# A decoder layer's input projection: rows turned unnormalised, the root applied to the products, and three loads asked for in another order

## The chip, the cores and the metric

The kernel runs on one core of one Trainium2 chip. The metric is the device time of one execution in microseconds (us). Five engines matter: TensorE (PE, with PEld for its weight loads), VectorE (DVE), ScalarE (ACT), GpSimd (POOL) and SyncE (SP). SP and POOL issue the transfers that are named here; both run on the core's 16 DMA engines.

## What is computed

One inference step of a hybrid decoder layer on 1024 prompt rows and 8 sample rows of width 1024. What matters here is its front:

```
h    = x * rsqrt(mean(x*x) + 1e-6) * g_mix
proj = h @ w_in                       # 1024 x 1184: 512 pooling | 384 query | 256 key-value | 32 rotary
c_q  = rms_norm(proj[query], g_q_a)   # and ckv = rms_norm(proj[key-value], g_kv_a)
kpe  = rope(proj[rotary])
```

Behind it come attention of the prompt, attention of the samples over 8192 cached positions each, the output projection, and a gated MLP. They make up over nine tenths of the time and are not touched.

## The kernel before, in words

The function `inputs_and_heads` runs the front. Rows are taken in 9 tiles n of 128: `ORDER` puts the 8 sample rows first (n = 0), then the prompt's 8 tiles. `x` has two buffers, used in turn. Products are made in three fp32r passes: each operand is split in a high part (ACT, names ending in `hi`) and the rest (DVE, names ending in `lo`), and TensorE multiplies high by high, high by low and low by high.

The weights `w_in` come as 8 blocks of 128 rows (592 KB each) through a ring of 4 buffers. ACT makes `w_hi` of a block (L331, with the gain `g_mix` as a scale), DVE makes `w_lo` (L496), and only then may SP ask for the block that takes the buffer (L220 waits for `w_lo_done`). This section calls the blocks 0 to 7.

Per tile, before: ACT `stats(n)` squares and sums the row and makes a guess of the root by Ln and Exp (L269 to L271, `gx_done`). DVE `norm_x(n)` refines it by a Newton step and writes the normalised row `xn` (L454 to L458, `xn_done`). PE `x_unit(n, half)` turns `xn` in two halves of 4 transposes (L362, `x_turned`). ACT `hi(n)` (L279) and DVE `lo(n)` (L464) split what was turned. PE `part(n, k)` multiplies block k: 9 matmuls in 3 passes (L395). ACT `latents(n)` sums the squares of the query and key-value products, guesses their roots (L287 to L291) and copies the pooling part out (L296, `u_out`). DVE `latents(n)` refines the roots and scales the products (L472 to L482) and copies the rotary part out (L487, `kpe_out`). POOL rotates that (L534 to L539, `roped`), and SP stores it and asks for the next tile of x. PE turns the three results (`post_unit`, L383), and ACT `kept(n)` keeps them (L305 to L315).

The order on each engine is written out by hand. PE works tiles 0 and 1 together while the weights arrive: part(0,0), part(0,1), part(0,2), part(0,3), part(1,0), part(0,4), part(1,1), and so on, since `LAG` is 3. A part of tile 0 or 1 waits for its block's `w_lo_done`. From tile 2 on, PE waits before a tile for the `kpe_out` and `u_out` of two tiles before. POOL waits for `w_lo_done` 2 and then asks for the two gains, spread over all partitions, and the two rotary tables.

Behind tile 8, `Heads` begins: PE `project(pe, 0)`, then the last tile's post_units; ACT `weights_hi` and `squares(0)`, and behind them `kept` of tile 8.

Of the kernel before, what the change touches and what calls it, by code (L numbers as in the profile page):

```python
# [12 lines left out]
ALU = mybir.AluOpType  # L13
ACT = mybir.ActivationFunctionType
# [3 lines left out]
P = 128  # L18
D = 1024
# [6 lines left out]
NT = SEQ // P + 1  # L26
PT = NT - 1
PW = D // 2
# [5 lines left out]
RQ = 384  # L34
# [90 lines left out]
def inputs_and_heads(nc, io, keep):  # L125
# [9 lines left out]
    with ExitStack() as stack:  # L135
# [5 lines left out]
        w_lo = c.sb("w_lo", [P, DC, INW], F32R)  # L141
        eps = c.sb("eps", [P, 1])

        x, xn = (keep.room[:, n * D:(n + 2) * D].rearrange("p (b d) -> p b d", b=2) for n in (0, 2))
        junk = keep.room[:, 4 * D:5 * D]
        g_mix = c.sb("gain_x", [P, DC])
        hT_hi = c.sb("hT_hi", [P, 2, DC, P], F32R)
# [14 lines left out]
        gl = c.sb("gl", [P, NT, 2])  # L162
        tl = c.sb("tl", [P, NT, 2])
        rl = c.sb("rl", [P, NT, 2])
        tr = c.ps("tr", [P, 2, 512])
        out = c.ps("out", [P, 2, 3, 512])
        state = keep.room[0:NB * HIST, 5 * D:5 * D + PW]
# [6 lines left out]
        eps_set = c.sem("eps_set")  # L174
        pad_set = c.sem("pad_set")
        w_hi_done, w_lo_done = c.sem("w_hi_done"), c.sem("w_lo_done")
        ssx_done, gx_done, xn_done = c.sem("ssx_done"), c.sem("gx_done"), c.sem("xn_done")
        act_step, dve_step, pool_step = c.sem("act_step"), c.sem("dve_step"), c.sem("pool_step")
        x_turned, u_turned, q_turned, kv_turned = (c.sem("x_turned"), c.sem("u_turned"), c.sem("q_turned"),
                                                   c.sem("kv_turned"))  # L180
# [18 lines left out]
        @block.sync  # L199
        def _(sp):  # L200
            def load_x(n):
                i = ORDER[n]
                if n >= 2:
                    sp.wait_ge(xn_done, n - 1)
                if i < PT:
                    sp.dma_start(x[:, n % 2, :], x_rows[i]).then_inc(x_in[n % 2], 16)
                else:
                    sp.wait_ge(pad_set, 1)
                    sp.dma_start(x[0:NB, n % 2, :], io["x_sample"].rearrange("b s d -> (b s) d"))\
                      .then_inc(x_in[n % 2], 16)  # L210

            load_x(1)
            load_x(0)
            sp.dma_start(keep.ident[:], io["ident"]).then_inc(ident_in, 16)
            for k in range(WB):
                sp.dma_start(w_raw[k], io["w_in"][0, k * P:(k + 1) * P, :]).then_inc(w_in[k], 16)
            load_x(2)
            for k in range(WB, DC):
                sp.wait_ge(w_lo_done, k - WB + 1)
                sp.dma_start(w_raw[k % WB], io["w_in"][0, k * P:(k + 1) * P, :]).then_inc(w_in[k % WB], 16)  # L220

            load_x(3)
            sp.dma_start(state, io["state_pool"][0].rearrange("b r c -> (b r) c")).then_inc(state_in, 16)
            for t, name in ((keep.w_uk, "w_uk"), (keep.w_uv, "w_uv")):
                sp.dma_start(t[:], io[name][0].rearrange("(c p) h d -> p c (h d)", p=P)).then_inc(w_kv_in, 16)

            sp.dma_start(io["new_pool_sample"][0, :, 0:HIST - 1, :], io["state_pool"][0, :, 1:HIST, :])\
              .then_inc(copied, 16)
            sp.dma_start(io["new_conv_sample"][0, :, 0, :], io["state_conv"][0, :, 1, :]).then_inc(copied, 16)
            for n, i in enumerate(ORDER):  # L230
                if n >= 2 and n + 2 < NT:
                    load_x(n + 2)
                if n == 2:
                    heads.load_queries(sp)
                if n == NT - 1:
                    heads.sync(sp)
                rows = P if i < PT else NB
                dst = (lambda name, w: io[f"new_{name}_prompt"][0, 0, i * P:(i + 1) * P, :] if i < PT
                       else io[f"new_{name}_sample"][0, :, 0, :])
                sp.wait_ge(ckv_normed, n + 1)  # L240
                sp.dma_start(dst("ckv", RK), ckv_nat[0:rows, n % 2, :]).then_inc(stored_kv[n % 2], 16)
                if i >= PT - 1:
                    sp.wait_ge(u_out, n + 1)
                    if i < PT:
                        sp.dma_start(io["new_pool_prompt"][0, 0, :, :], u_nat[P - HIST:P, n % 2, :])\
                          .then_inc(stored_u, 16)
                    else:
                        sp.dma_start(io["new_pool_sample"][0, :, HIST - 1, :], u_nat[0:NB, n % 2, :])\
                          .then_inc(stored_u, 16)
                sp.wait_ge(roped, n + 1)  # L250
                sp.dma_start(dst("kpe", DR), keep.kpe[0:rows, i, :]).then_inc(stored_pe, 16)
            sp.wait_ge(stored_kv[0], 16 * ((NT + 1) // 2))
            sp.wait_ge(stored_kv[1], 16 * (NT // 2))
            sp.wait_ge(stored_pe, 16 * NT)
            sp.wait_ge(stored_u, 32)
            sp.wait_ge(copied, 32)
            sp.wait_ge(w_kv_in, 32)

        @block.scalar
        def _(act):  # L260
# [22 lines left out]
            def latents(n):  # L283

                act.wait_ge(projected, n + 1)
                b = n % 2
                step(nc.scalar.activation(junk[:, 0:RQ], out[:, b, 1, 0:RQ], ACT.Square, accum_out=ssl[:, n, 0:1]))  # L287
                step(nc.scalar.activation(junk[:, 0:RK], out[:, b, 2, 0:RK], ACT.Square, accum_out=ssl[:, n, 1:2]))
                step(nc.scalar.activation(lnl[:, n, 0:1], ssl[:, n, 0:1], ACT.Ln, bias=eps[:], scale=1.0 / RQ))
                step(nc.scalar.activation(lnl[:, n, 1:2], ssl[:, n, 1:2], ACT.Ln, bias=eps[:], scale=1.0 / RK))  # L290
                nc.scalar.activation(gl[:, n, :], lnl[:, n, :], ACT.Exp, scale=-0.5).then_inc(gl_done, 1)  # L291
                if n >= 2:
                    act.wait_ge(u_turned, n - 1)
                if n == 2:
                    act.wait_ge(stored_u, 16)
                nc.scalar.activation(u_nat[:, b, :], out[:, b, 0, 0:PW], ACT.Copy).then_inc(u_out, 1)  # L296

            def kept(n):

# [22 lines left out]
                                     .rearrange("p g (b r) -> p g b r", r=HIST), ACT.Copy).then_inc(state_kept, 1)  # L322

            act.wait_ge(eps_set, 1)
            stats(0)
            stats(1)
            hi(0)
            act.wait_ge(gain_in, 16)
            for k in range(DC):
                act.wait_ge(w_in[k % WB], 16 * (k // WB + 1))  # L330
                nc.scalar.activation(w_hi[:, k, :], w_raw[k % WB], ACT.Copy, scale=g_mix[:, k:k + 1]).then_inc(w_hi_done, 1)  # L331
                if k == 0:
                    hi(1)
                if k == 4:
                    stats(2)
            hi(2)
# [16 lines left out]
        def _(pe):  # L353
            pe.wait_ge(ident_in, 16)

            def x_unit(n, half):
                if half == 0:
                    pe.wait_ge(xn_done, n + 1)
                free(half)
                for j in range(4):  # L360
                    k = 4 * half + j
                    last = nc.tensor.transpose(tr[:, half, j * P:(j + 1) * P], xn[:, n % 2, k * P:(k + 1) * P],  # L362
                                               keep.ident[:])
                last.then_inc(x_turned, 1)
                user[half] = (lo_done, 2 * n + half + 1)
# [78 lines left out]
        def _(dve):  # L444
# [2 lines left out]
            nc.vector.memset(eps[:], EPS).then_inc(eps_set, 1)  # L447
            nc.vector.memset(keep.uT[:, :, 0:HIST], 0.0)

            def norm_x(n):  # L450

                at = slice(n, n + 1)
                dve.wait_ge(gx_done, n + 1)
                step(nc.vector.tensor_scalar(tx[:, at], ssx[:, at], 1.0 / D, EPS, ALU.mult, ALU.add))  # L454
                step(newton_rsqrt(nc.vector, step, rx[:, at], tx[:, at], gx[:, at], lnx[:, at]))
                if n >= 2:
                    dve.wait_ge(x_turned, 2 * n - 2)
                nc.vector.tensor_scalar(xn[:, n % 2, :], x[:, n % 2, :], rx[:, at], None, ALU.mult).then_inc(xn_done, 1)  # L458

            def lo(n):  # L460

# [7 lines left out]
            def latents(n):  # L469
                b = n % 2  # L470
                dve.wait_ge(u_out, n + 1)
                step(nc.vector.tensor_scalar(tl[:, n, 0:1], ssl[:, n, 0:1], 1.0 / RQ, EPS, ALU.mult, ALU.add))  # L472
                step(nc.vector.tensor_scalar(tl[:, n, 1:2], ssl[:, n, 1:2], 1.0 / RK, EPS, ALU.mult, ALU.add))
                step(newton_rsqrt(nc.vector, step, rl[:, n, :], tl[:, n, :], gl[:, n, :], lnl[:, n, :]))
                if n >= 1:
                    dve.wait_ge(q_turned, n)
                nc.vector.scalar_tensor_tensor(out=cq_nat[:], in0=out[:, b, 1, 0:RQ], scalar=rl[:, n, 0:1],
# [6 lines left out]
                dve.wait_ge(cq_normed, n + 1)  # L484
                if n >= 1:
                    dve.wait_ge(roped, n)
                nc.vector.tensor_copy(kpe_raw[:], out[:, b, 2, RK:RK + DR]).then_inc(kpe_out, 1)  # L487

            norm_x(0)
            norm_x(1)  # L490
            lo(0)
            dve.wait_ge(gain_in, 16)
            for k in range(DC):
# [4 lines left out]
                                               op1=ALU.subtract).then_inc(w_lo_done, 1)  # L498
                if k == 0:
                    lo(1)  # L500
                if k == 4:
                    norm_x(2)
            dve.wait_ge(const_in, 16 * 4)
            lo(2)
            latents(0)
            norm_x(3)
            latents(1)
            for n in range(2, NT):
                if n + 1 < NT:
                    lo(n + 1)  # L510
                if n + 2 < NT:
                    norm_x(n + 2)
                latents(n)
            heads.vector(dve)

# [2269 lines left out]
```

## Time and profile before

| | |
|---|---|
| median of 3 runs | 2344.34 us (2342.59 to 2346.95) |
| profiled execution | 2341.02 us |
| its span, first to last instruction | 2339.2 us |
| mean granted TensorE clock | 0.974 of full |
| PE busy | 2221.9 us, 95% of the span |
| DVE, ACT, POOL busy | 1432.4, 957.0, 351.0 us |

The span is that of one execution. A timeline row gives start, duration, engine, line, operation, what is written and what is read, how many were merged, and in brackets how long the engine stood idle before it and what ended that.

### The profile page before, as it was taken

The numbers are of one execution on the slowest core, as the hardware profiler recorded it, in microseconds if no ns is written. First come the engines' busy times: TensorE is split into PE (matmuls) and PEld (weight loads), VectorE is DVE, ScalarE is ACT, GpSimd is POOL, SyncE is SP. The second block draws the span as 40 slices with busy tenths as digits, with TensorE's granted clock in tenths as the row PEclk, the third lists the DMA queues.
The fourth block names the chain that finished last, engine by engine and source line by source line (L and its number), as shares of the span: only waits on it lengthen the run. The fifth ranks groups of instructions, "written<-read, shape, count | busy, mean of one in ns | idle before, by whom it ended". The sixth has DMA issues, their size and how long they took to land.

```text
span 2339.2 us, 34070 instructions
## 1 busy us (share of the span) xinstructions
PE 2221.9 (95%) x12929; PEld 1864.7 (80%) x12929; DVE 1432.4 (61%) x2682; ACT 957.0 (41%) x1829; POOL 351.0 (15%) x447
## 2 busy tenths in 40 slices
PE   8998899699899998989898999999999999999999
PEld 7977566588687777868686877879999999978776
DVE  4348776376566665756565666657676676744445
ACT  4445565355354444535454555331111111133333
POOL 2027201401211202121212103200000000000000
PEclk9999999799999999999999999999999999999999
DMA  5200100610301204040404003331111111133443
GB/s 167 61 17 1 58 24 10 276 41 6 149 19 59 104 6 162 5 162 6 162 6 171 10 28 127 101 94 45 45 50 49 45 45 45 36 137 126 163 160 137
DMA packets 94626, 182.16 MB, mean 78 GB/s; under 512 B 9264, under 2 KB 64384, under 8 KB 86127
## 3 DMA queue, kind: packets, MB, share of 16 engines
q1 hardware_dynamic: 78781, 95.48, 12.8%
q0 software_dynamic: 15712, 84.92, 9.6%
q8 instruction: 82, 1.34, 0.2%
q14 instruction: 51, 0.42, 0.1%
HBM read 166.34 MB, written 14.35 MB: 77 GB/s over the span
## 4 chain that ended last, share of the span: by engine, by line
PE 74%; another core or an unknown queue 3%; DVE 2%; issue 2%; ACT 1%; DMA 0%; POOL 0%; SPq 0%; DVEq 0%; ACTq 0%; POOLq 0%
PE ca_banks L1662 29%; PE ca_banks L2296 21%; PE ca_banks L2565 10%; PE ca_banks L1638 4%; PE ca_banks L1743 4%; PE ca_banks L1690 3%; PE ca_banks L1678 1%; PE ca_banks L1670 1%; PE ca_banks L2543 0%; DVE ca_cells L2140 0%; DVE ca_lo L2025 0%; PE ca_banks L1774 0%; DVE ca_room L2403 0%; DVE ca_down_lo L2600 0%
## 5 line engine op out<-in xcount | busy, mean ns | idle before, releaser
L1662 PE MATMUL ca_banks<-cache_w_hi,ca_hi 128*128 128x512 f32 x1024 | 434.1, 424 | 60.8 <-DVE ca_cells L2138 37.2
L1934 ACT ACTIVATE ca_banks<-ca_banks 128x512 f32<-128x512 f32 x512 | 297.3, 582 | 401.0 <-PE ca_banks L1662 258.1
L1662 PE MATMUL ca_banks<-cache_w_hi,ca_lo 128*128 128x512 f32 x1024 | 409.4, 400 | 0.0
L1662 PE MATMUL ca_banks<-cache_w_lo,ca_hi 128*128 128x512 f32 x1024 | 409.3, 400 | 0.0
L2140 DVE TENSOR_REDUCE ca_cells<-ca_banks 128x8 f32<-128x512 f32 x512 | 348.3, 681 | 0.0
L1662 PEld LDWEIGHTS ca_banks<-cache_w_hi,ca_hi 128*128 128x128 f32 x1024 | 196.8, 192 | 103.7 <-issue 52.3
L2025 DVE TENSOR_TENSOR ca_lo<-ca_banks,ca_hi 128x512 fp32r<-128x512 f32 x256 | 175.8, 687 | 121.2 <-ACT ca_hi L1834 88.8
L2138 DVE TENSOR_TENSOR ca_cells<-ca_banks,attn_coef 128x8 f32<-128x8 f32 x512 | 84.5, 165 | 256.4 <-ACT ca_banks L1934 206.9
L1662 PEld LDWEIGHTS ca_banks<-cache_w_hi,ca_lo 128*128 128x128 f32 x1024 | 197.4, 193 | 46.6
L1662 PEld LDWEIGHTS ca_banks<-cache_w_lo,ca_hi 128*128 128x128 f32 x1024 | 198.1, 193 | 32.9
L1834 ACT ACTIVATE ca_hi<-ca_banks 128x512 fp32r<-128x512 f32 x256 | 152.6, 596 | 113.7 <-PE ca_banks L1638 74.6
L2403 DVE RECIPROCAL ca_room<-ca_room 128x1032 f32<-128x1032 f32 x22 | 145.3, 6603 | 0.8
L2565 PE MATMUL ca_banks<-ca_down_hi,ca_g_hi 128*128 128x512 f32 x352 | 114.1, 405 | 5.5 <-DVE ca_g_lo L2603 5.2
L2600 DVE TENSOR_TENSOR ca_down_lo<-ca_down_raw,ca_down_hi 128x1024 fp32r<-128x1024 f32 x44 | 53.9, 1225 | 99.3 <-ACT ca_down_hi L2590 99.3
L2296 PE MATMUL ca_banks<-mlp_h_hi,ca_gate_hi 128*128 128x344 f32 x528 | 113.4, 321 | 0.6 <-DVE mlp_h_lo L2103 0.6
L2296 PE MATMUL ca_banks<-mlp_h_lo,ca_gate_hi 128*128 128x344 f32 x528 | 113.3, 320 | 0.0
L2341 ACT ACTIVATE ca_room<-ca_banks 128x1032 f32<-128x1032 f32 x22 | 22.8, 1035 | 219.9 <-PE ca_banks L2296 219.9
L2296 PE MATMUL ca_banks<-mlp_h_hi,ca_gate_lo 128*128 128x344 f32 x528 | 112.7, 319 | 0.0
L2296 PE MATMUL ca_banks<-mlp_h_hi,ca_up_hi 128*128 128x344 f32 x528 | 112.2, 321 | 0.0
L2296 PE MATMUL ca_banks<-mlp_h_lo,ca_up_hi 128*128 128x344 f32 x528 | 111.6, 319 | 0.0
L2296 PE MATMUL ca_banks<-mlp_h_hi,ca_up_lo 128*128 128x344 f32 x528 | 111.5, 319 | 0.0
L2565 PE MATMUL ca_banks<-ca_down_lo,ca_g_hi 128*128 128x512 f32 x352 | 110.5, 395 | 0.0
(404 smaller groups left out, 4042.4 us busy)
## 6 DMA issues: line engine op xcount, KB each, us to landing
ca_down_raw<-in_w_down SPq DMA_DIRECT2D x44, 512.0 KB, 3.3
keep_w_uv<-in_w_gate SPq DMA_DIRECT2D x22, 512.0 KB, 3.9
ca_up_raw<-in_w_up SPq DMA_DIRECT2D x22, 512.0 KB, 3.6
keep_ctx<-in_w_down SPq DMA_DIRECT2D x22, 512.0 KB, 3.6
late_room<-in_x_prompt SPq DMA_DIRECT2D x8, 512.0 KB, 4.0
ca_m<-mixed_scratch SPq DMA_DIRECT2D x8, 512.0 KB
ca_w_raw<-in_w_o SPq DMA_DIRECT2D x16, 256.0 KB, 2.6
ca_x<-in_x_prompt SPq DMA_DIRECT2D x8, 512.0 KB, 4.3
```

The lines of the kernel that those rows point to most:

```text
L1638: last = nc.tensor.transpose(TT[:, n % 2, (2 * t + ck) * P:(2 * t + ck + 1) * P], src, keep.ident[:])
L1662: last = nc.tensor.matmul(KK[:, t, :], x[:, n % 2, t, ck, :], w[:, par, ck, :], start=(m == 0), stop=(m == 5))
L1690: last = nc.tensor.matmul(CT[q * 32:q * 32 + NH, 0:RK], probs[:, t, :], v, start=(t < 4), stop=(t >= TILES - 3))
L1743: last = nc.tensor.matmul(OUT[0:n, a, g, :], h[:, k, 0:n], w[:, k, g * 512:(g + 1) * 512], start=(k == 4 * a and q == 0), stop=(k == 4 * a ...
L1834: nc.scalar.activation(hi[:, n % 2], TT[:, n % 2, :].rearrange("p (t c k) -> p t c k", t=2, c=2), ACT.Copy).then_inc(hi_done, 1)
L1934: nc.scalar.activation(SQ[:, t, :], KK[:, t, :], ACT.Square).then_inc(squared, 1)
L2025: nc.vector.tensor_tensor(lo[:, n % 2], TT[:, n % 2, :].rearrange("p (t c k) -> p t c k", t=2, c=2), hi[:, n % 2].bitcast(F32), ALU.subtra ...
L2138: nc.vector.tensor_tensor(raw[:, par, 2 * n + t, :], KK[:, t, :].rearrange("p (h d) -> p h d", d=DN)[:, :, 0], keep.coef[:, b, :], ALU.mul ...
L2140: nc.vector.tensor_reduce(ss[:, par, 2 * n + t, :], SQ[:, t, :].rearrange("p (h d) -> p h d", d=DN), AX.X, ALU.add).then_inc(summed, 1)
L2296: ins = nc.tensor.matmul(GU[kind][:, j, :], w[kind][:, k, :], h[:, k, j * F3:(j + 1) * F3], start=(k == 0 and n == 0), stop=(k == DC - 1 a ...
L2403: link(nc.vector.reciprocal(sig, sig))
L2565: last = nc.tensor.matmul(self.OUT[t][:, h, :], g[b][:, t * P:(t + 1) * P], w[b][:, h * 512:(h + 1) * 512], start=(f == 0 and k == 0), sto ...
```

## The change

Nine edits, all in `inputs_and_heads`:

1. PE turns the raw `x`; `norm_x` and the buffer `xn` are gone. `x_unit` waits for the transfer of x itself, and load_x(n) for n >= 2 waits until tile n - 2 is turned and its squares are summed.
2. DVE `root_x(n)` makes the root `rx` and, new, `r2`: rx squared over 384 and over 256.
3. ACT's two Ln of `latents` take `r2` as a scale read from memory, behind a new wait for `root_done`.
4. ACT's copy of the pooling part takes `rx` as its scale.
5. DVE's two means of `latents` take `r2`; the first is no longer waited for by itself.
6. DVE multiplies the latents' root by `rx`, one more small step.
7. DVE's copy of the rotary part becomes a product with `rx`.
8. ACT does stats(0) and stats(1) behind blocks 1 and 2 and not ahead of everything; DVE does root_x(0) to root_x(2) behind blocks 2 to 4.
9. SP asks for the identity, tile 1 of x, weight block 0, the sample rows, then blocks 1 to 3.

```diff
             def load_x(n):
                 i = ORDER[n]
                 if n >= 2:
-                    sp.wait_ge(xn_done, n - 1)
+                    sp.wait_ge(x_turned, 2 * n - 2)
+                    sp.wait_ge(gx_done, n - 1)
...
+            sp.dma_start(keep.ident[:], io["ident"]).then_inc(ident_in, 16)
             load_x(1)
+            sp.dma_start(w_raw[0], io["w_in"][0, 0:P, :]).then_inc(w_in[0], 16)
             load_x(0)
-            sp.dma_start(keep.ident[:], io["ident"]).then_inc(ident_in, 16)
-            for k in range(WB):
+            for k in range(1, WB):
                 sp.dma_start(w_raw[k], io["w_in"][0, k * P:(k + 1) * P, :]).then_inc(w_in[k], 16)
             load_x(2)
...
-                step(nc.scalar.activation(lnl[:, n, 0:1], ssl[:, n, 0:1], ACT.Ln, bias=eps[:], scale=1.0 / RQ))
-                step(nc.scalar.activation(lnl[:, n, 1:2], ssl[:, n, 1:2], ACT.Ln, bias=eps[:], scale=1.0 / RK))
+                act.wait_ge(root_done, n + 1)
+                step(nc.scalar.activation(lnl[:, n, 0:1], ssl[:, n, 0:1], ACT.Ln, bias=eps[:], scale=r2[:, n, 0:1]))
+                step(nc.scalar.activation(lnl[:, n, 1:2], ssl[:, n, 1:2], ACT.Ln, bias=eps[:], scale=r2[:, n, 1:2]))
...
-                nc.scalar.activation(u_nat[:, b, :], out[:, b, 0, 0:PW], ACT.Copy).then_inc(u_out, 1)
+                nc.scalar.activation(u_nat[:, b, :], out[:, b, 0, 0:PW], ACT.Copy, scale=rx[:, n:n + 1]).then_inc(u_out, 1)
...
             act.wait_ge(eps_set, 1)
-            stats(0)
-            stats(1)
             hi(0)
...
                 if k == 0:
                     hi(1)
+                if 1 <= k <= 2:
+                    stats(k - 1)
                 if k == 4:
                     stats(2)
...
                 if half == 0:
-                    pe.wait_ge(xn_done, n + 1)
+                    pe.wait_ge(x_in[n % 2], 16 * (n // 2 + 1))
+                    if n == 0:
+                        pe.wait_ge(pad_set, 1)
...
-            def norm_x(n):
+            def root_x(n):
 
                 at = slice(n, n + 1)
                 dve.wait_ge(gx_done, n + 1)
                 step(nc.vector.tensor_scalar(tx[:, at], ssx[:, at], 1.0 / D, EPS, ALU.mult, ALU.add))
                 step(newton_rsqrt(nc.vector, step, rx[:, at], tx[:, at], gx[:, at], lnx[:, at]))
-                if n >= 2:
-                    dve.wait_ge(x_turned, 2 * n - 2)
-                nc.vector.tensor_scalar(xn[:, n % 2, :], x[:, n % 2, :], rx[:, at], None, ALU.mult).then_inc(xn_done, 1)
+                step(nc.vector.tensor_tensor(tx[:, at], rx[:, at], rx[:, at], ALU.mult))
+                nc.vector.tensor_scalar(r2[:, n, 0:1], tx[:, at], 1.0 / RQ, None, ALU.mult)
+                nc.vector.tensor_scalar(r2[:, n, 1:2], tx[:, at], 1.0 / RK, None, ALU.mult).then_inc(root_done, 1)
...
-                step(nc.vector.tensor_scalar(tl[:, n, 0:1], ssl[:, n, 0:1], 1.0 / RQ, EPS, ALU.mult, ALU.add))
-                step(nc.vector.tensor_scalar(tl[:, n, 1:2], ssl[:, n, 1:2], 1.0 / RK, EPS, ALU.mult, ALU.add))
+                nc.vector.tensor_scalar(tl[:, n, 0:1], ssl[:, n, 0:1], r2[:, n, 0:1], EPS, ALU.mult, ALU.add)
+                step(nc.vector.tensor_scalar(tl[:, n, 1:2], ssl[:, n, 1:2], r2[:, n, 1:2], EPS, ALU.mult, ALU.add))
                 step(newton_rsqrt(nc.vector, step, rl[:, n, :], tl[:, n, :], gl[:, n, :], lnl[:, n, :]))
+                step(nc.vector.tensor_scalar(rl[:, n, :], rl[:, n, :], rx[:, n:n + 1], None, ALU.mult))
...
-                nc.vector.tensor_copy(kpe_raw[:], out[:, b, 2, RK:RK + DR]).then_inc(kpe_out, 1)
-
-            norm_x(0)
-            norm_x(1)
+                nc.vector.tensor_scalar(kpe_raw[:], out[:, b, 2, RK:RK + DR], rx[:, n:n + 1], None, ALU.mult)\
+                  .then_inc(kpe_out, 1)
+
             lo(0)
...
-                if k == 4:
-                    norm_x(2)
+                if 2 <= k <= 4:
+                    root_x(k - 2)
```

## Rows read from the trace of the kernel before

**Rows 1.** The page, part 1: busy time of the engines.
```profile
PE 2221.9 (95%) x12929; PEld 1864.7 (80%) x12929; DVE 1432.4 (61%) x2682; ACT 957.0 (41%) x1829; POOL 351.0 (15%) x447
```

**Rows 2.** Timeline of PE, 9 to 25 us.
```profile
9.03 1.94 PE L362 MATMUL in_tr<-keep_ident,late_room 128*128 128x128 f32 x8 [9.03 <-DVE late_room L458]
...
14.38 1.35 PE L395 MATMUL in_out<-in_w_hi,in_hT_hi 128*128 128x512 f32 x3 [0.83 <-DVE in_w_lo L496]
...
20.87 0.71 PE L395 MATMUL in_out<-in_w_hi,in_hT_hi 128*128 128x512 f32 x3
...
24.12 0.70 PE L395 MATMUL in_out<-in_w_hi,in_hT_hi 128*128 128x512 f32 x3
```

**Rows 3.** Timeline of SP: when transfers are issued.
```profile
0.76 0.39 SPq L206 DMA_DIRECT2D late_room<-in_x_prompt  x1
...
2.39 0.36 SPq L214 DMA_DIRECT2D keep_ident<-in_ident  x1
2.79 1.38 SPq L216 DMA_DIRECT2D in_w_raw<-in_w_in  x3
...
8.91 0.33 SPq L206 DMA_DIRECT2D late_room<-in_x_prompt  x1
14.36 4.25 SPq L220 DMA_DIRECT2D in_w_raw<-in_w_in  x3
```

**Rows 4.** Issue to landing (last number, us): tile 1; blocks 0, 4, 6.
```profile
late_room<-in_x_prompt SPq DMA_DIRECT2D x1, 512.0 KB, 4.4
...
in_w_raw<-in_w_in SPq DMA_DIRECT2D x1, 592.0 KB, 6.3
...
in_w_raw<-in_w_in SPq DMA_DIRECT2D x1, 592.0 KB, 3.6
...
in_w_raw<-in_w_in SPq DMA_DIRECT2D x1, 592.0 KB, 8.0
```

**Rows 5.** Timeline of ACT, 5 to 28 us.
```profile
5.42 1.06 ACT L269 ACTIVATE late_room<-late_room 128x1024 f32<-128x1024 f32 x1 [3.39 <-DMA late_room<-in_x_sample]
...
7.04 1.04 ACT L269 ACTIVATE late_room<-late_room 128x1024 f32<-128x1024 f32 x1
...
14.09 2.44 ACT L331 ACTIVATE in_w_hi<-in_w_raw,in_gain_x 128x1184 fp32r<-128x1184 f32 x2
...
26.33 1.28 ACT L331 ACTIVATE in_w_hi<-in_w_raw,in_gain_x 128x1184 fp32r<-128x1184 f32 x1 [4.24 <-DMA in_w_raw<-in_w_in]
```

**Rows 6.** Timeline of DVE, 18 to 29 us.
```profile
18.16 1.45 DVE L496 SCALAR_TENSOR_TENSOR in_w_lo<-keep_ctx,in_gain_x,in_w_hi 128x1184 fp32r<-128x1184 f32 x1
...
20.95 0.15 DVE L454 TENSOR_SCALAR in_tx<-in_ssx 128x1 f32<-128x1 f32 x1
...
21.91 0.75 DVE L458 TENSOR_SCALAR late_room<-late_room,in_rx 128x1024 f32<-128x1024 f32 x1
...
27.65 1.45 DVE L496 SCALAR_TENSOR_TENSOR in_w_lo<-in_w_raw,in_gain_x,in_w_hi 128x1184 fp32r<-128x1184 f32 x1 [3.62 <-ACT in_w_hi L331]
```

**Rows 7.** Stretches: length, engines' busy us, granted clock, DMA share, GB/s.
```profile
20.00:23.00 3.00, 3.00 (x18) 2.76 (x17) 2.83 (x8) 2.03 (x5) 0.00 (x0) 1.00 1.04 142
23.00:28.00 5.00, 5.00 (x30) 4.61 (x29) 1.38 (x2) 1.28 (x1) 0.00 (x0) 1.00 0.99 369
...
160.00:164.00 4.00, 3.71 (x13) 3.25 (x14) 3.76 (x11) 1.86 (x6) 0.00 (x0) 0.64 0.00 0
```

**Rows 8.** Timeline of PE: its three later waits in the front.
```profile
43.50 0.80 PE L395 MATMUL in_out<-in_w_hi,in_hT_hi 128*128 128x512 f32 x3 [0.48 <-DVE in_kpe_raw L487]
...
60.16 0.41 PE L383 MATMUL in_tr<-keep_ident,in_ckv_nat 128*128 128x128 f32 x2 [0.75 <-ACT mid_uT L305]
...
160.29 0.41 PE L383 MATMUL in_tr<-keep_ident,in_ckv_nat 128*128 128x128 f32 x2 [4.32 <-ACT mid_uT L305]
```

**Rows 9.** Two ACT copies by line (ns min/median/max), with and without a scale from memory.
```profile
L828 ACT ACTIVATE late_room<-in_tr,hd_gqk_col x16: 666/670/682, 172.8 to 237.5; 96x512 f32<-96x512 f32 x16
...
L824 ACT ACTIVATE mid_kT<-in_tr x16: 584/592/594, 170.5 to 235.4; 96x512 f32<-96x512 f32 x16
```

More of the change, by code:

```diff
@@ L142, in inputs_and_heads @@
         eps = c.sb("eps", [P, 1])
-        x, xn = (keep.room[:, n * D:(n + 2) * D].rearrange("p (b d) -> p b d", b=2) for n in (0, 2))
+        x = keep.room[:, 0:2 * D].rearrange("p (b d) -> p b d", b=2)
         junk = keep.room[:, 4 * D:5 * D]
@@ L164, in inputs_and_heads @@
         rl = c.sb("rl", [P, NT, 2])
+        r2 = c.sb("r2", [P, NT, 2])
         tr = c.ps("tr", [P, 2, 512])
@@ L176, in inputs_and_heads @@
         w_hi_done, w_lo_done = c.sem("w_hi_done"), c.sem("w_lo_done")
-        ssx_done, gx_done, xn_done = c.sem("ssx_done"), c.sem("gx_done"), c.sem("xn_done")
+        gx_done, root_done = c.sem("gx_done"), c.sem("root_done")
         act_step, dve_step, pool_step = c.sem("act_step"), c.sem("dve_step"), c.sem("pool_step")
@@ L361, in x_unit @@
                     k = 4 * half + j
-                    last = nc.tensor.transpose(tr[:, half, j * P:(j + 1) * P], xn[:, n % 2, k * P:(k + 1) * P],
+                    last = nc.tensor.transpose(tr[:, half, j * P:(j + 1) * P], x[:, n % 2, k * P:(k + 1) * P],
                                                keep.ident[:])
@@ L505, in _ @@
             latents(0)
-            norm_x(3)
+            root_x(3)
             latents(1)
@@ L511, in _ @@
                 if n + 2 < NT:
-                    norm_x(n + 2)
+                    root_x(n + 2)
                 latents(n)
```

## The prediction

> **What bounds the kernel now.** I read the page first. PE is busy 95% of the span [rows 1], so what the change can move is PE idle time, and it can only move it in the front, whose last instruction lies near 160 us. A microsecond gained or lost there goes through to the end, since everything behind is a chain of semaphores on PE.
>
> Next the timeline of PE in the first 25 us [rows 2]. PE's first transpose starts at 9.03, behind DVE's write of the normalised row. Its first product starts at 14.38, behind `w_lo` of block 0. From 17.5 to 43 us PE runs without a gap; part(0,3) starts at 20.87 and part(0,4) at 24.12, so a part takes (24.12 - 20.87)/2 = 1.63 us. Hence the start only counts if PE does not have to wait again for a later block.
>
> Then SP's timeline, the landings, and the timelines of ACT and DVE [rows 3 to 6], to see how far blocks are ahead of PE. Block 3 is through DVE at 18.16 + 1.45 = 19.61, which is 1.26 before part(0,3). Block 6 is through at 27.65 + 1.45 = 29.10, and part(0,6) starts four parts after part(0,4), at 30.62: 1.5 us ahead. The reader is to see that the cover is thin: PE can come at most 1.3 us earlier before it waits for weights, and a block that comes later eats it.
>
> Last, PE's later waits [rows 8]: 0.48 us for `kpe_out` before tile 2, 0.75 us at 60, and 4.32 us at the end, for the copy of the last tile.
>
> **The change part by part.**
>
> *Start.* The stats and norm ahead of the first transpose go. PE now waits for the identity and the sample rows, which stand behind tile 1 and block 0 in SP's queue. Ahead of the sample's end lie 64 + 512 + 592 + 32 = 1200 KB, the same as up to the end of block 0 before. That one was issued at 2.79 and landed 6.3 later, at 9.1 [rows 3, 4]; now it is issued at about 0.76 + 2 x 0.4 = 1.56, that is 1.2 earlier. So the sample lands about 7.9. From below: tile 1 alone lands at 0.76 + 4.4 = 5.2 [rows 3, 4], and block 0 needs 592 KB at the 369 GB/s of a full stretch [rows 7], 1.6 us more: 6.8. From above: nothing gained from the earlier issue, 9.1. I take 7.9, call it T; before, T was 9.03. The first product follows at T + (14.38 - 9.03) = 13.25, 1.1 us earlier.
>
> *Stats among the blocks.* The two stats cost ACT (7.04 - 5.42) = 1.62 us each [rows 5] and now stand between blocks 1, 2 and 3. Before, ACT ended blocks 1 and 2 at 14.09 + 2.44 = 16.53 and block 3 at 17.70. Counted from T, block 3 ends at T + 8.67 + 3.24 = 19.8. DVE gets block 2 at T + 7.5 + 1.62 = 17.0 and is through at 18.5. Then it does root_x(0): 8 small operations at (21.91 - 20.95)/5 = 0.19 each [rows 6], 1.55 us, to 20.05. Then block 3, to 21.5. Part(0,3) starts at 21.55 and not at 20.87: **0.7 us later**. The 1.1 us of the start are gone. With T at 6.8 the same sum gives 0.4 earlier, with T at 9.1 it gives 1.9 later.
>
> *Tile 2 ahead of block 4.* Before, tile 2 was asked for at 8.91 and block 4 at 14.36, alone on the queue: it landed in 3.6 us [rows 3, 4]. Now load_x(2) waits for `gx_done` 1, the end of stats(0). That is at T + 6.3 + 1.7 = 15.9, and blocks 4 to 7 are queued on SP behind it. Block 4 is issued at 16.3, behind 512 KB. Alone it would land at 19.9; behind tile 2 (1.4 us at 369 GB/s) at 21.3. POOL's gains and tables are asked for after `w_lo_done` 2, at 15.8 to 18, and share the DMA engines. What they do shows in block 6 before, which took 8.0 us and not 3.6 and left ACT idle for 4.24 [rows 4, 5]; in 20 to 23 us all DMA engines are busy at only 142 GB/s [rows 7]. If block 4 meets all of that, it lands at 16.3 + 8.0 + 1.4 = 25.7. I take the middle, 23.2 to 23.5, say 23.2, since in the trace the loss sits some 3 us behind POOL's first request, which is 19 to 22 here, while tile 2 and block 4 are under way. From landing to the end of DVE's part takes 29.10 - 26.33 = 2.77 us: 26.0. Part(0,4) is due at 21.55 + 3.25 = 24.8. So PE waits **1.15 us** (0 at best, 3.7 at worst).
>
> The Trainium skill (DMA: Bandwidth & Descriptors, Queues, rings and completion order) says that each DMA engine serves queues with work in turn, a packet at a time, so the slow transfers of POOL's queue do hold up SP's. By equal turns alone an estimate for block 4 would be twice its 1.6 us of traffic: landing near 22.9, a wait of 0.9 us, next to my 1.15.
>
> *Behind it.* Block 5: stats(2) still stands after block 4 on ACT, so DVE is through with it near 29.2; due is 26.0 + 3.25 = 29.25. Just covered. Block 6 is asked for at 18.6 (before 18.3), block 7 at 21.6; they land by 27.5 and 29, due through DVE at 32.5 and 36. Covered. Tile 2 is turned at 34 and later: covered. Tile 3 waits for nothing new.
>
> *Scales from memory.* Per tile ACT has three more operands from memory. A copy with one takes 670 ns against 592 without [rows 9], so 0.08 each, 0.25 in all. Below is nothing (the Ln already reads eps from memory), above 0.1 each. DVE gets one more dependent step, 0.19, and saves a dependent pitch of about 0.1; root_x sheds the 0.75 us pass and adds three small ones, off the path. So `u_out` and `kpe_out` come 0.35 us later per tile. This is hidden in tiles 1 to 7, where PE asks for them a whole tile (13 us of products) later. It is not hidden before tile 2, where PE already waits 0.48 [rows 8]: **+0.35**. And not at the end, where the last tile's `latents` runs ACT, DVE, POOL, ACT, then PE's 4.32 us wait [rows 8]: **+0.35**. The 0.75 us at 60 hangs on a load that is asked for after tile 1's rotary store, which moves with PE: no change. The new wait for `root_done` is over a tile early. The pass that DVE loses covers nothing.
>
> *Sum.* 0.7 + 1.15 + 0.35 + 0.35 = 2.55 us on the profiled execution's 2341.02: 2343.6. Its span is 1.8 us shorter than its time, and both shift alike. That execution lies 3.3 us under the median of the runs shown, so the forecast beside the median is 2344.34 + 2.55 = 2346.9 us, or 0.11% slower, which is inside the 0.2% (4.7 us) that a measurement of this kernel can tell.
>
> **The rivals.**
>
> *A. The early start is kept (0.27).* T is near 6.8 and block 4 comes by 21.3, since the gains pass when the queue is empty. Then part(0,3) is 0.4 early, nothing waits at block 4, and 0.7 goes for the scales: +0.3; with T at the 5.4 at which the sample lands now [rows 5] it is -1.1. Time 2343.2 to 2344.7, no change either. For it: SP issues block 0 1.2 us earlier. Against it: ACT's two stats stand in any case between blocks 1 and 3.
>
> *B. Slower beyond 0.2% (0.14).* The place is block 4. It lands at 25.7, as block 6 did before, with POOL's tables on the engines. PE waits 3.7 us at part(0,4). Behind the 4.32 us wait before, the granted clock of 160 to 164 us is 0.64 of full [rows 7], between its levels of 1.2 and 2.4 GHz; that is 0.36 x 4 = 1.4 us lost. Then 0.7 + 3.7 + 1.4 + 0.7 = 6.5: 2350.8 us. It decides from a wait of 3.3 us on, so a landing after 25.4 or so, less if the clock falls too. For it: block 6's row. Against it: block 4 stands ahead of blocks 5 to 7 in the ring.
>
> *C. Faster beyond 0.2% (0.02).* That needs 4.7 us, and the start holds 1.1 to 3.6 us of PE's time between its old and its earliest possible first transpose, of which the blocks' cover lets 1.3 through.
>
> **How the numbers follow.** The forecast, +1 to +4.7 us, has 0.57; A 0.27; B 0.14; C 0.02. Same is forecast plus A, 0.84; slower 0.14; faster 0.02. The likeliest gives 2346.9. The range reaches down to A with its best start (2343.2) and the 1.8 us by which the lowest of the runs shown lies below their median, 2341.5, and up to B, 2351.
>
> **What would show it.** First transpose near 7.9 and first product near 13.2; part(0,3) near 21.5 behind `w_lo` of block 3; a wait of about 1 us at part(0,4) with ACT released by the transfer of block 4; 0.8 us and not 0.48 before tile 2; 4.6 and not 4.32 at the end. The prediction is wrong if block 4 lands before 21.5 (A) or after 25 (B), or if PE's pace stays at half through the new gaps, which costs 1.4 us for each such stretch.

## The result, and the profile after

The changed kernel takes 2349.87 us (median of 42 runs, 2342.54 to 2359.62) and the one before 2345.30 us (42 runs, 2340.39 to 2355.90). The ratio is 1.0021, 95% interval 1.0013 to 1.0028: **about 4.6 us or 0.2% slower**. The interval leaves out 1, so the change does cost time, though little. The forecast was 2.55 us slower, with a range of 2341.5 to 2351.0.

The profiled execution after takes 2347.57 us, with a span of 2345.8 against 2339.2. It lies 2.3 us under its kernel's median, and the one before, 2341.02, lies 4.3 us under its own, so the two profiles differ by 2 us more than the medians. PE is as busy as before [rows 1], 3 us more:

```profile
PE 2225.0 (95%) x12929; PEld 1866.9 (80%) x12929; DVE 1432.3 (61%) x2709; ACT 960.5 (41%) x1829; POOL 350.6 (15%) x447
```

Now the timeline of PE after; these rows answer to [rows 2] and [rows 8] (lines moved by 6):

```profile
7.96 1.94 PE L368 MATMUL in_tr<-keep_ident,late_room 128*128 128x128 f32 x8 [7.96 <-DMA late_room<-in_x_sample]
...
13.31 1.35 PE L401 MATMUL in_out<-in_w_hi,in_hT_hi 128*128 128x512 f32 x3 [0.76 <-DVE in_w_lo L502]
...
21.47 0.80 PE L401 MATMUL in_out<-in_w_hi,in_hT_hi 128*128 128x512 f32 x3 [0.89 <-DVE in_w_lo L502]
...
27.18 1.16 PE L401 MATMUL in_out<-in_w_hi,in_hT_hi 128*128 128x512 f32 x3 [2.21 <-DVE in_w_lo L502]
28.13 1.19 PE L401 MATMUL in_out<-in_w_lo,in_hT_hi 128*128 128x512 f32 x3
...
31.52 0.71 PE L401 MATMUL in_out<-in_w_hi,in_hT_lo 128*128 128x512 f32 x3
...
48.80 0.80 PE L401 MATMUL in_out<-in_w_hi,in_hT_hi 128*128 128x512 f32 x3 [1.07 <-DVE in_kpe_raw L494]
...
78.50 0.41 PE L389 MATMUL in_tr<-keep_ident,in_ckv_nat 128*128 128x128 f32 x2 [0.56 <-ACT mid_uT L309]
...
93.80 0.41 PE L389 MATMUL in_tr<-keep_ident,in_ckv_nat 128*128 128x128 f32 x2 [0.24 <-ACT mid_uT L309]
...
125.08 0.41 PE L389 MATMUL in_tr<-keep_ident,in_ckv_nat 128*128 128x128 f32 x2 [0.62 <-ACT mid_uT L309]
...
155.28 0.71 PE L401 MATMUL in_out<-in_w_hi,in_hT_lo 128*128 128x512 f32 x3
...
167.26 0.57 PE L389 MATMUL in_tr<-keep_ident,in_ckv_nat 128*128 128x128 f32 x2 [4.92 <-ACT mid_uT L309]
```

Read it from top to bottom as a running difference to the kernel before. The first transpose comes at 7.96 and not 9.03, the first product at 13.31 and not 14.38: 1.07 us won. Part(0,3) starts at 21.47 and not 20.87: the win is gone. Part(0,4) starts at 27.18 and not 24.12: 3.06 us late, behind a wait of 2.21. Its passes (three products of one kind, a row each above) then take 1.16 to 1.19 us and not 0.70, until about 31: at the end of this stretch PE is 4.7 us late, 1.65 more. Of that 0.1 comes behind every such wait, since the first pass takes 0.64 us to the next and not 0.54 even at full pace (experiments 4 and 8); the half pace itself costs 1.5. The wait before tile 2 has grown from 0.48 to 1.07: 5.3 us late. In the tiles three waits appear where one of 0.75 was: the last pass of the front starts at 155.28 and not 148.92, 6.4 late. The wait at the end has grown from 4.32 to 4.92: 7.0 late. The span is 6.6 longer. So between these two executions the whole difference lies in the front.

Stretches of the kernel after (length, busy us of the engines, granted clock, DMA share, GB/s). The first two answer to [rows 7]:

```profile
20.00:23.00 3.00, 2.11 (x12) 1.65 (x11) 2.49 (x9) 0.00 (x0) 0.00 (x0) 1.00 0.97 264
23.00:28.00 5.00, 2.79 (x15) 2.29 (x14) 2.08 (x5) 3.58 (x6) 0.00 (x0) 0.94 1.01 405
27.00:31.00 4.00, 3.82 (x13) 3.44 (x14) 3.64 (x11) 3.73 (x5) 0.00 (x0) 0.57 1.03 342
```

The last row is the stretch at half pace: a granted clock of 0.57.

The requests on SP after, against [rows 3]:

```profile
1.66 0.43 SPq L216 DMA_DIRECT2D in_w_raw<-in_w_in  x1
2.14 0.38 SPq L211 DMA_DIRECT2D late_room<-in_x_sample  x1
...
16.05 0.33 SPq L208 DMA_DIRECT2D late_room<-in_x_prompt  x1
16.43 2.56 SPq L223 DMA_DIRECT2D in_w_raw<-in_w_in  x3
```

Tile 2 is asked for at 16.05 and block 4 at 16.43, where it was 8.91 and 14.36. ACT, against [rows 5], gets block 4 at 24.35 after 4.42 us without work, 7.9 us after the request, and with stats(0) at 14.26 ahead of block 2:

```profile
14.26 1.04 ACT L272 ACTIVATE late_room<-late_room 128x1024 f32<-128x1024 f32 x1
...
24.35 1.29 ACT L333 ACTIVATE in_w_hi<-in_w_raw,in_gain_x 128x1184 fp32r<-128x1184 f32 x1 [4.42 <-DMA in_w_raw<-in_w_in]
```

### The profile page after: what moved, and what is told of

It reads as the page before. It is cut to its first block, busy times and chain, and to the rows that moved or that the text cites. A ratio compares the mean times of both kernels' runs of the same rounds, so it can differ in the third digit from the quotient of the medians.

```text
span 2345.8 us, 34107 instructions
## 1 busy us (share of the span) xinstructions
PE 2225.0 (95%) x12929; PEld 1866.9 (80%) x12929; DVE 1432.3 (61%) x2709; ACT 960.5 (41%) x1829; POOL 350.6 (15%) x447
## 4 chain that ended last, share of the span: by engine, by line
PE 75%; another core or an unknown queue 3%; DVE 2%; issue 1%; ACT 1%; DMA 0%; POOL 0%; SPq 0%; DVEq 0%; ACTq 0%; POOLq 0%
PE ca_banks L1668 29%; PE ca_banks L2302 21%; PE ca_banks L2571 10%; PE ca_banks L1644 5%; PE ca_banks L1749 4%; PE ca_banks L1696 3%; PE ca_banks L1684 1%; PE ca_banks L1676 1%; PE ca_banks L2549 0%; PE ca_banks L1780 0%; DVE ca_room L2409 0%; DMA ca_x<-in_x_prompt 0%; ACT ca_banks L1940 0%; DVE ca_lo L2031 0%
```

## The experiments

Single spans differ by several us from one execution to the next (the 42 runs of the kernel before span 15 us), so kernels that ran once are read in the front: where PE's products start and how long it waits. Experiments 1, 2 and 4 and the profile of experiment 3 took 2347.98, 2349.89, 2349.72 and 2348.94 us in one execution each, against 2347.04 in one of the kernel before on that chip; that ranks none of them. Ratios are to the kernel before on the same chip in the same session.

### 1. Block 4 ahead of tile 2

```diff
-            load_x(2)
             for k in range(WB, DC):
                 sp.wait_ge(w_lo_done, k - WB + 1)
                 sp.dma_start(w_raw[k % WB], ...)
+                if k == WB:
+                    load_x(2)
```

> The changed kernel with tile 2 of x asked for behind block 4 instead of ahead of it. Theory (block 4 is late because it stands behind tile 2, whose request now waits for stats(0)): block 4 is asked for at about 13.3 us and not 16.4, lands by 17.5, the 2.21 us wait before part(0,4) is gone, with it the stretch at half pace behind it, part(0,4) starts near 24.7 and not 27.18, and tile 2's first product near 44.9 and not 48.80. Rival (the gains and tables of POOL slow whatever is under way at 18 to 22 us): the wait moves to part(0,5), with 1 us or more. The 0.89 us wait before part(0,3) stays under both.

Block 4 is asked for at 12.98 and lands in 3.8 us. PE of this kernel:

```profile
21.14 0.81 PE L402 MATMUL in_out<-in_w_hi,in_hT_hi 128*128 128x512 f32 x3 [0.65 <-DVE in_w_lo L503]
44.45 0.80 PE L402 MATMUL in_out<-in_w_hi,in_hT_hi 128*128 128x512 f32 x3 [1.06 <-DVE in_kpe_raw L495]
```

Between the two PE never waits: the 2.21 us and the half pace are gone, and tile 2's products start 4.35 us earlier than at 48.80. POOL's tables now meet block 5: ACT waits 1.53 us for it, but it had cover, and no wait of PE came of it. The theory holds. The last pass of the front starts at 151.21 us, so 4.1 of the 6.4 us are gone and 2.3 stay.

### 2. POOL's gains and tables late

```diff
-            pool.wait_ge(w_lo_done, 2)
+            pool.wait_ge(w_lo_done, DC)
```

> The changed kernel with POOL's two gains and two rotary tables asked for behind w_lo_done 8 instead of 2. Theory (tile 2 ahead of block 4 costs 1.4 us and the tables cost the rest of its lateness): block 4 lands near 21.3 us and not 24.35, the wait before part(0,4) is gone. Rival (SP's own queue is the whole of it): block 4 still lands at 24 and the wait of 2.2 us stays. Tile 2's first product near 44.9 under the theory, near 48.8 under the rival.

SP's order is that of the changed kernel. Block 4 is asked for at 16.06 or a little later and lands after 4.5 us, not 7.9. ACT of this kernel:

```profile
20.59 1.28 ACT L333 ACTIVATE in_w_hi<-in_w_raw,in_gain_x 128x1184 fp32r<-128x1184 f32 x1 [1.03 <-DMA in_w_raw<-in_w_in]
```

Its wait before part(0,4) is gone, tile 2's products start at 44.43 us. So the lateness of block 4 has two halves that both are needed: it stands behind tile 2, and it thus comes to lie under POOL's transfers. Take either away and PE doesn't wait. The theory holds; the landing was 0.7 us earlier than the 21.3 that I had reckoned.

### 3. The arithmetic alone, in the order of before

stats(0) and stats(1) ahead of everything on ACT, root_x(0) and root_x(1) first on DVE, SP's requests as before. It was profiled once and later timed in 11 runs.

```diff
+            load_x(1)
+            load_x(0)
             sp.dma_start(keep.ident[:], io["ident"]).then_inc(ident_in, 16)
-            load_x(1)
-            sp.dma_start(w_raw[0], ...)
-            load_x(0)
-            for k in range(1, WB):
+            for k in range(WB):
...
             act.wait_ge(eps_set, 1)
+            stats(0)
+            stats(1)
             hi(0)
```

> The changed kernel with the order of the requests and the places of stats and root_x as before: the new arithmetic alone. Theory (the scales read from memory and the additional step cost 0.3 us per tile, which shows wherever PE stood at a wait or close to one): the wait before tile 2 is 0.8 to 1.1 us against 0.48, waits of 0.2 to 0.6 us for the copy of u_pool appear in several tiles, the wait at the end is near 4.9 against 4.32; together 1.3 to 2 us lost behind the weights. The transposes start at 7.2 to 8.7 us and the first product near 12.6, no wait at part(0,3) or part(0,4), since tile 2 is asked for at 8 us again. Rival (the steady tiles hide it): the time from tile 2's first product to the last one of the front as in the kernel before, 105.4 us, and only the wait before tile 2 is longer.

> The arithmetic alone in the old order, as in the third run, now timed. Theory (1.5 us won at the start by the transposes that don't wait for a norm are given back as 0.6 us before tile 2, 1 us in the tiles and 0.6 at the end): ratio to the kernel before 0.9995 to 1.0005. Rival (the scales cost the whole of the changed kernel's loss): 1.0015 or above.

PE in the first profile:

```profile
6.64 1.97 PE L367 MATMUL in_tr<-keep_ident,late_room 128*128 128x128 f32 x8 [6.64 <-DMA keep_ident<-in_ident]
...
42.56 0.81 PE L400 MATMUL in_out<-in_w_hi,in_hT_hi 128*128 128x512 f32 x3 [1.06 <-DVE in_kpe_raw L493]
72.20 0.41 PE L388 MATMUL in_tr<-keep_ident,in_ckv_nat 128*128 128x128 f32 x2 [0.49 <-ACT mid_uT L308]
...
118.81 0.41 PE L388 MATMUL in_tr<-keep_ident,in_ckv_nat 128*128 128x128 f32 x2 [0.80 <-ACT mid_uT L308]
160.97 0.66 PE L388 MATMUL in_tr<-keep_ident,in_ckv_nat 128*128 128x128 f32 x2 [4.91 <-ACT mid_uT L308]
```

The first product comes at 12.57, 1.8 us before that of the kernel before. Tile 2 starts 0.94 earlier in spite of the longer wait, and the last pass starts at 149.00 against 148.92: all given back in the tiles, then 0.6 at the end. From tile 2's first product to the last pass it is 106.44 us, against 105.42 before. In the profile of the timed runs tile 2 starts at 43.07 and the last pass at 150.00, 106.93 us, with waits of 0.52, 0.53, 0.20 and 0.75 in the tiles. Timed, the ratio is 0.9999, interval 0.9989 to 1.0010. So the arithmetic, in the old order, costs nothing that can be told: its start, 1.8 us earlier, pays for what it loses in the tiles and at the end. In the changed kernel the new order gives that start away again and adds the waits for the weights. The tiles do not hide the scales; that step of the prediction falls.

### 4. Tiles 4 to 8 of x asked for one tile earlier

```diff
-                if n >= 2 and n + 2 < NT:
-                    load_x(n + 2)
+                if n >= 1 and n + 3 < NT:
+                    load_x(n + 3)
```

> The changed kernel with tiles 4 to 8 of x asked for one tile earlier, ahead of the stores of the tile before (the buffer is free by then). Theory (the waits of 0.56, 0.24 and 0.62 us for the copy of u_pool at 78, 94 and 125 us come from x landing late, since its request stands behind the rotary store, which the longer latents make later): these waits are gone, and from tile 2's first product to the last product of the front it takes 1.1 to 1.4 us less than 106.5 us. Rival (ACT itself is late, x has nothing to do with it): they stay. The start of the kernel is as in the changed one.

In the changed kernel with this edit, the rows name no wait of PE between tile 2's start and the end:

```profile
27.07 0.80 PE L401 MATMUL in_out<-in_w_hi,in_hT_hi 128*128 128x512 f32 x3 [2.16 <-DVE in_w_lo L502]
47.15 0.80 PE L401 MATMUL in_out<-in_w_hi,in_hT_hi 128*128 128x512 f32 x3 [1.05 <-DVE in_kpe_raw L494]
163.25 0.66 PE L389 MATMUL in_tr<-keep_ident,in_ckv_nat 128*128 128x128 f32 x2 [4.91 <-ACT mid_uT L309]
```

The last pass starts at 151.28, 104.13 us after 47.15: 2.35 less than in the changed kernel (106.48) and more than expected. The three waits make 1.42 of it; the rest lies in gaps too short for a row to name. So the waits at 78, 94 and 125 us hang on the landing of x: request behind the rotary store, `stats(n + 2)` waits for it on ACT, `kept(n - 1)` stands behind that, and PE waits for `u_kept`. This was the cover that I had taken to be a tile long.

It also shows something else: the same wait of 2.16 before part(0,4), and the passes behind it at 0.80, full pace. The stretch:

```profile
27.00:31.00 4.00, 3.92 (x22) 3.62 (x23) 3.65 (x11) 3.66 (x4) 0.00 (x0) 1.00 1.03 328
```

### 5. Stats behind block 3, tile 2 behind block 7

```diff
-                if 1 <= k <= 2:
-                    stats(k - 1)
-                if k == 4:
+                if k == 3:
+                    stats(0)
+                    stats(1)
+                if k == 7:
                     stats(2)
```

with root_x(0) and root_x(1) behind block 5 and root_x(2) behind block 7 on DVE, and load_x(2) behind SP's loop over the blocks.

> The changed kernel with stats(0) and stats(1) behind block 3 on ACT, stats(2) behind block 7, the three root_x behind blocks 5 and 7 on DVE, and tile 2 of x asked for behind block 7. Theory (two stats and a root_x between blocks 1 and 3 make the wait of 0.89 us before part(0,3), and block 4 is late behind tile 2): part(0,3) starts near 19.7 us without a wait, block 4 lands by 17.5 and part(0,4) starts near 23.0 without a wait; block 5 or 6 may be late behind POOL's tables, 0 to 1.5 us; tile 2's first product near 42 to 43.5, against 48.80 in the changed kernel and 43.50 in the one before. Rival (the start is bound by the landings of blocks 1 to 3): a wait of about 1 us before part(0,3) stays.

There is no wait between the first product at 13.01 and tile 2, whose products start at 42.60 us, 6.2 earlier than at 48.80. The wait of 0.89 before part(0,3) thus came from the two stats and the root, not from the landings. Its tiles have five waits of 0.30 to 0.69, 2.6 us together, and its last pass starts at 150.30, later than the 148.92 of the kernel before. The time was 2356.1 us in one run, on a chip where 29 runs of the kernel before have a median of 2351.81 and reach 2358.09; one run can't tell the two apart.

### 6. The kernel before with x asked for earlier

The edit of experiment 4, put in the kernel before.

> The kernel before with tiles 4 to 8 of x asked for one tile earlier. Theory (the kernel before stands close to a wait in every tile, since x lands just in time): its one wait of 0.75 us at 60 is gone, from tile 2's first product to the last of the front 104.1 to 104.7 us against 105.4, time 0.7 to 1.3 us less, which 5 rounds hardly tell from nothing. Rival: no difference in the front.

Tile 2 starts at 44.37 and the last pass at 148.51: 104.14 us, with no wait. Ratio 0.9999, 0.9988 to 1.0009: as foretold, not to be told from nothing. Tile 2 started 0.87 later than in the first profile though the first product was 0.39 earlier, since six passes of the start ran at half pace, against three (last section).

### 7. All of it, and the arithmetic with early rows

The first takes the order of experiment 5 (the text calls it the run before last), the edit of experiment 4, `pool.wait_ge(w_lo_done, 5)`, and the sample rows ahead of block 0. The second is experiment 3 with the edit of experiment 4.

> The run before last's order (stats behind block 3, tile 2 behind block 7) with the sample rows asked for ahead of block 0, tiles 4 to 8 of x one tile earlier, and POOL's tables behind w_lo_done 5. Theory (every loss of the changed kernel has its own place and goes with it, and what is left is the scales' 0.6 us before tile 2 and 0.6 at the end): transposes from 6 us, first product at 11.5 to 12.5, no wait from part(0,1) to part(1,7) or at most 0.5 us, tile 2's first product near 41, the last product of the front near 144.5 against 148.92 before and 155.28 changed; time 3 to 4 us under the kernel before, ratio 0.9982 to 0.9988. Rival (what is won in the front is given back behind it): the front ends 4 us earlier and the ratio is 1.000 or above.

> The new arithmetic in the order of the kernel before, with tiles 4 to 8 of x asked for one tile earlier. Theory: front as in the run of the arithmetic alone up to tile 2 (42.56 us), then no waits up to the end's 4.91: the last product of the front near 146.7 against 148.92 before; time about 1.6 us under the kernel before, ratio 0.9993. Rival (the waits in the tiles come from the longer latents themselves): the waits of 0.2 to 0.8 us stay and the last product is at 149.

| kernel | first product | tile 2 | last pass | ratio to before |
|---|---|---|---|---|
| before | 14.38 | 43.50 | 148.92 | 1 |
| changed | 13.31 | 48.80 | 155.28 | 1.0021 (1.0013 to 1.0028) |
| all of it | 11.05 | 41.52 | 145.66 | 0.9992 (0.9982 to 1.0002) |
| arithmetic, early rows | 12.41 | 42.63 | 146.78 | 0.9982 (0.9972 to 0.9993) |

The changed kernel's ratio is that of the result, 42 runs of each; the other two have 11 and 12 runs, on another chip. Both have no wait in the tiles, 104.1 us each. The second is faster than the kernel before by 0.07 to 0.28%, with a front that is 2.1 us ahead (0.9991); its last pass at 146.78 is where it was expected. It did not run beside the changed kernel. The first has the earliest front, 3.3 us ahead of the kernel before, though tile 2 and the last pass came 0.5 and 1.2 us later than expected. Its ratio misses the expected 0.9982 to 0.9988, and its interval would allow those 3.3 us (0.9986) as well as nothing, so its rival (given back behind the front) is neither shown nor ruled out. That it is behind the second in time though ahead in the front, I can't explain beyond the width of the intervals.

### 8. The changed kernel twice more

> The changed kernel once more, unaltered, to see which of its losses repeat. Theory (the waits are set by requests and engines, the pace by when the clock falls and rises, which differs between executions of one kernel): the waits of 0.3 to 0.9 us before part(0,3), of 2.2 before part(0,4), 1.06 before tile 2 and 4.9 at the end are there again within 0.1 us; a stretch at half pace behind the 2.2 us wait may be there or not, so tile 2's first product is near 47.1 or near 48.8 us. Rival (the first execution was a chance): block 4 lands at another time by 1 us or more.

> The changed kernel a third time, unaltered. As for the second: waits as before within 0.1 us, the half pace behind part(0,4)'s wait there or not.

The second execution:

```profile
26.74 0.96 PE L401 MATMUL in_out<-in_w_hi,in_hT_hi 128*128 128x512 f32 x3 [2.05 <-DVE in_w_lo L502]
48.35 0.81 PE L401 MATMUL in_out<-in_w_hi,in_hT_hi 128*128 128x512 f32 x3 [1.06 <-DVE in_kpe_raw L494]
```

and the third:

```profile
27.15 0.80 PE L401 MATMUL in_out<-in_w_hi,in_hT_hi 128*128 128x512 f32 x3 [2.26 <-DVE in_w_lo L502]
47.24 0.81 PE L401 MATMUL in_out<-in_w_hi,in_hT_hi 128*128 128x512 f32 x3 [1.06 <-DVE in_kpe_raw L494]
```

The waits before part(0,3), before part(0,4), before tile 2 and at the end repeat within about 0.2 us (0.1 was expected), and block 4 reaches ACT at 23.92 and 24.33, so the rival falls. In the tiles they don't repeat: 0.38 and 0.55 us in the second, 0.28, 0.44, 0.52 and 0.64 in the third. Nor does the half pace: with the first profile and experiment 4 there are four executions with this wait. It is 2.21 us long in the first, 2.05 in the second, 2.26 in the third and 2.16 in experiment 4. The granted clock of 27 to 31 us is 0.57 in the first and the second, and 1.00 in the other two. From part(0,4) to tile 2 the first two take 21.6 us and the others 20.1, which gives the 1.5 us. What tells them apart stays open: the length of the wait does not.

The two executions took 2350.83 and 2349.58 us. On the same chip the kernel before has a median of 2344.63 (15 runs), and the arithmetic in the old order one of 2344.30 (experiment 3, 11 runs).

## Why the prediction was right, and which terms were too small

The sign, the place and most of the order of events were right; the time lies in the range. The likeliest case was 2.55 us slower and the measured one 4.6, on the way to rival B and just inside the +4.7 us at which the forecast ended. That it stays inside is in part luck: the terms as measured come to more (see the sum below). One sign that the prediction had named for being wrong did appear: PE's pace stayed at half behind a new gap, in two of four executions. And the 0.75 us at 60, which was to stay, is gone, while waits that were not foretold stand in other tiles.

**Start: right.** First transpose at 7.96 (7.9 foretold), first product at 13.31 (13.25), so T was sized well from the landing of block 0 before and the earlier request; over the seven executions with this order of requests the first transpose starts at 7.6 to 8.0.

**Part(0,3): right.** 21.47 us against 21.55 foretold, behind `w_lo` of block 3; experiment 5 shows that the stats are what makes it.

**Block 4: the mechanism right, the term too small.** I took the middle between no interference and all of it, 23.2, and it landed at 24.35, so PE waited 2.21 and not 1.15. Experiments 1 and 2 each take one of the two causes away and PE's wait with it. The bound from above, block 6's 8.0 us from request to landing, was the better row: 7.9 measured. The 1.4 us for tile 2 did not come on top of it, as I had it in the upper bound of 25.7; that the tables' delay and tile 2's traffic overlap is my reading of it, not shown by a run of its own. The prediction's estimate by equal turns, 22.9, lies further from the measured 24.35 than the sum's 23.2.

**Clock: put at nothing in the sum, and only in rival B for a longer wait.** It costs 1.5 us in two of four executions, some 0.8 on the mean. The prediction's price for such a stretch, 1.4, was right; that a wait of 2 us could bring it was not foreseen. I had seen waits of 0.48 and 0.75 that left the pace as it was and one of 4.32 that did not [rows 8], and took 2 us or so to be with the former, with no row between.

**Scales: 0.6 per tile and not 0.35.** ACT and DVE in tile 0 before:

```profile
39.79 0.29 ACT L289 ACTIVATE in_lnl<-in_ssl,in_eps 128x1 f32<-128x1 f32 x1
...
40.56 0.58 ACT L296 ACTIVATE late_room<-in_out 128x512 f32<-128x512 f32 x1
```
```profile
41.17 0.15 DVE L472 TENSOR_SCALAR in_tl<-in_ssl 128x1 f32<-128x1 f32 x1 [1.66 <-ACT late_room L296]
...
43.26 0.18 DVE L487 COPY in_kpe_raw<-in_out 128x32 f32<-128x32 f32 x1
```

and after:

```profile
44.49 0.39 ACT L293 ACTIVATE in_lnl<-in_ssl,in_eps,in_r 128x1 f32<-128x1 f32 x1
...
45.44 0.67 ACT L300 ACTIVATE late_room<-in_out,in_rx 128x512 f32<-128x512 f32 x1
```
```profile
46.15 0.21 DVE L478 TENSOR_SCALAR in_tl<-in_ssl,in_r 128x1 f32<-128x1 f32 x1 [1.95 <-ACT late_room L300]
...
47.31 0.23 DVE L481 TENSOR_SCALAR in_rl<-in_rl,in_rx 128x2 f32<-128x2 f32 x1
...
48.50 0.24 DVE L494 TENSOR_SCALAR in_kpe_raw<-in_out,in_rx 128x32 f32<-128x32 f32 x1
```

A Ln takes 388 ns against 295 and the copy 672 against 579 (medians of nine), so ACT adds 0.093 us three times, not 0.08. On DVE each step with an operand from memory takes 0.20 to 0.24 where its like took 0.15 to 0.18, which I had at nothing. From the first mean's start to the start of the rotary product it is 2.35 us against 2.09. In sum 0.28 + 0.26 + 0.06 = 0.60, the last for the rotary product itself; the two waits that show it grew by 0.59 and 0.60. The Trainium skill (ScalarE: Activation LUTs, What ACT_TABLE_LOAD costs) says that each operand read per partition from memory adds about 93 ns to an ACTIVATE; the trace agrees, with 93 for the Ln and 93 for the copy.

**"Hidden in tiles 1 to 7": wrong.** The step that failed named PE's wait for `kpe_out`, which is a tile away. The load of x was not: it is asked for behind the rotary store (72.51 after), ACT has it 3.65 us later, and `stats` and `kept` follow there:

```profile
76.16 1.06 ACT L272 ACTIVATE late_room<-late_room 128x1024 f32<-128x1024 f32 x1 [6.48 <-DMA late_room<-in_x_prompt]
...
77.78 0.58 ACT L309 ACTIVATE mid_uT<-in_tr 128x512 f32<-128x512 f32 x1
```

and in the kernel before:

```profile
72.68 0.58 ACT L305 ACTIVATE mid_uT<-in_tr 128x512 f32<-128x512 f32 x1
...
73.43 0.39 PE L383 MATMUL in_tr<-keep_ident,in_ckv_nat 128*128 128x128 f32 x2
```

After, PE's key-value transposes wait and start 0.14 us behind the end of that copy of `u_pool` (78.36 to 78.50). Before, they started 0.17 us behind it (73.26 to 73.43): no wait, but no cover either. So 0.6 us later latents become waits, in three tiles here and in two and four of the repeats. It costs 1.06 us in this profile (105.42 to 106.48), 0.6 and 1.7 in the two repeats, and experiment 4 takes it away: with x asked for earlier the tiles take 104.13 us with the scales and 104.14 without (experiment 6), so there they are hidden.

**Sum.** 3.06 for the start, 0.1 behind the wait, 0.6, 1.06, 0.6, and 1.5 in half of the executions give 5.4 to 7.0, about 6.2 on the mean; the runs say 4.6, interval 3.0 to 6.6. The profile that all is counted from is a good one of the kernel before: in experiment 6, whose edit does not touch the start, three more of its passes ran at half pace there, 1.3 us. So the front covers the measured difference. Whether anything small is won or lost behind it, these runs can't tell.

Rival A (the early start is kept) falls with the wait at part(0,3). Rival C's 4.7 us were reached by no kernel here: experiment 7 has the earliest front of all, 3.3 us before. But its limit of 1.3 us of cover was too tight, since ACT and DVE split the blocks earlier too when PE starts earlier: experiment 3 starts its products 1.8 us earlier and in its first profile waits for no block longer than 0.38.

## What to carry to other kernels

An earlier start is worth only the cover of what comes next: count, for each later block, how far its landing lies ahead of its use, and what you have put into the engine and the queue before it. A load that waits on a semaphore holds up every load behind it in its queue, and a transfer of another queue then meets it at another time; both together made the largest wait here, and moving one line takes it away, though not the rest of the loss. And before an added step is called hidden, follow all who wait for it, down to the load that is asked for behind a store.

## What the runs showed of the hardware

At the start of the front, products run at half pace for a while, a pass taking about 1.0 us to the next and not 0.54. How many differs between executions: three passes in the kernel before and in experiment 2, four in the changed kernel and its second execution, three in its third, five in experiment 1, six in experiments 4 and 6, in the same place of the kernel. Where nothing else holds PE up, six against three are 1.3 us, as much as many an edit of the front brings.

POOL's four transfers, 464 KB (two rows spread over all partitions and two tables), move a block's landing from 4.5 to 7.9 us after its request (experiment 2 against the changed kernel, whose repeats show 7.7 and 8.0), though by their size alone they would take 1.3 us at the 369 GB/s of [rows 7]. With them the DMA engines moved 250 GB/s in 17 to 21 us and 311 in 21 to 25, busy for 0.86 and 1.01; without them 381 and 379, busy for 0.99.
